# Chunk stage of an RWKV-7 layer: the triangular solution's levels taken for both halves in turn

## The chip, the cores and the metric

The kernel runs on one core of one Trainium2 chip. Its engines each have their own instruction stream: TensorE (PE), VectorE (DVE), ScalarE (ACT), GpSimd (POOL) and SyncE (SP), which issues DMAs. They wait for each other through semaphores. The metric is the device time of one execution in microseconds, the median of several runs.

## What is computed

Two layers of a decoder run for one prompt of 1040 tokens and 32 sample tokens: latent attention, a squared-ReLU MLP, RWKV-7 time mixing, and an MLP again. The change lies in the time mixing of the prompt, which is this recurrence over the tokens, for 16 heads of 64:

```python
def _wkv_step(S, inp):
    r, w, k, v, a, b = inp
    sa = jnp.einsum('bhvk,bhk->bhv', S, a)
    S = S * w[:, :, None, :] + sa[..., None] * b[:, :, None, :] + v[..., None] * k[:, :, None, :]
    return S, jnp.einsum('bhvk,bhk->bhv', S, r)
...
S_T, y = lax.scan(_wkv_step, wkv0.astype(jnp.float32),
                  (tm(r), tm(decay), tm(k), tm(v), tm(-kk), tm(kk * a)))
```

Then each head's output is normalised, a bonus term is added, and it is gated and projected.

## The kernel before

The recurrence is computed in chunks of 128 tokens: chunks 0 to 7 and a tail of 48 columns (16 prompt tokens and 32 sample tokens). Within a chunk the products between tokens form a lower triangular matrix for each head, and the solution of its system is applied to the values. Its inverse is built in levels: DVE inverts the 16-blocks (`low_inverses`), then PE joins pairs of blocks, in levels of 16, 32 and 64. Each level is a first product (matrix by the blocks so far), a copy back to the buffer, and a second product; the level of 64 has a transposition ahead of them. The 16 heads are taken as two halves (d = 0 and 1) of 8.

One chunk on **PE** (`chunk`, with line 1147 at its head): for half 0 the products of B with R and of K with both; the levels of 16, 32 and 64, with other small work as fillers between a level's two products; first sums, then `finals`, which is the solution product (inverse by first sums), the state's change, and the output. The same follows for half 1, with the next chunk's before-keys products (`before_keys`, which need DVE's `b_keys`) between its levels of 16 and 32. `keep_busy` (line 1014) multiplies the identity into a free bank, a product that nobody reads; there are nine of them in a chunk.

**DVE** masks what PE leaves in the banks (`b_with_r`, `k_with_both`, `before_keys`), takes the state (`new_half`), and prepares the next chunk: `sums` is the running sum of the decay, `a_keys` and `b_keys` build the keys, `low_inverses` comes near the end. It also finishes the chunk before: `centre`, `variances`, `scale_outputs`, `gated`.

**ACT** copies blocks to where PE reads them (`spread_16`, `spread_32`: four copies of 32 partitions for each buffer), copies banks back (`take`), and computes square roots, sigmoids and exponents for the next chunk (`norms`, `both_rates`, `decays`, `decays_before`, `key_factors`) and the square root `deviations` for the chunk before.

**POOL** has one queue in this order (`chunk`, line 1755): keys scaled for the next chunk; bonus terms and group norm of the chunk before (three operations, which wait for DVE's `scale_outputs`); `sums_before` for the next chunk (waits for DVE's `sums`; ACT's `decays_before` waits for it); decay times R; bonus; the store of Z.

Every engine runs its queue in order. The two rings of four banks each (`ra`, drained by ACT, and `rv`, drained by DVE) are filled by PE and drained in the same order, so the order of the copies on ACT and DVE is that of PE's products. Chunks 1 to 6 run in a loop of three rounds of two chunks.

Of the kernel before, what the change touches and what calls it, by code (L numbers as in the profile page):

```python
# [18 lines left out]
P = 128  # L19
# [141 lines left out]
def program(nc, A, O):  # L161
    ctx = ExitStack()
    with ctx:
# [180 lines left out]
        X4, X5, W5 = q(512), q(1024), q(1024)  # L344
# [10 lines left out]
        W4 = hx[:, 7168:8192]  # L355
# [25 lines left out]
        values_4 = [X5, W5]  # L381
# [80 lines left out]
        def _(pe):  # L462
# [532 lines left out]
            def turn_b_k(c, w):  # L995

                bk_b.wait(pe, c)
                for src in (Bt, Kt):
# [87 lines left out]
            def level_16(c, d, ma, filler):  # L1086
# [3 lines left out]
                for j in range(8):  # L1090
                    for rows, cols in diagonal(8 * d + j):
                        ins = mm(b[rows, j * 64:(j + 1) * 64], ma[rows, cols], X4[rows, j * 64:(j + 1) * 64], True, True)
                rv.done(ins)
                w4_at = rv.filled.n
                filler()
                if d == 1:
                    keep_busy(rv)
                b = narrow(rv, w4_at)
# [6 lines left out]
            def level_32(c, d, ma, filler):  # L1105
# [7 lines left out]
                w5_at = ra.filled.n  # L1113
                filler()
                xt_b.wait(pe, c, d + 1)
                keep_busy(ra)
                b = narrow(ra, w5_at)
                for j in range(8):
                    for rows, cols in diagonal(j):
                        ins = mm(b[rows, j * 64:(j + 1) * 64], W5[rows, j * 64:(j + 1) * 64], XT[rows, cols], True, True)  # L1120
                ra.done(ins)

            def level_64(d, ma, fillers):

                crossed_at = ra.filled.n
                fillers[2]()
                keep_busy(ra)
                b = narrow(ra, crossed_at)
                for j in range(8):
                    ins = turn(b[0:64, j * 64:(j + 1) * 64], XT[0:64, j * P:j * P + 64], 64)  # L1130
                ra.done(ins)
                turned_at = ra.filled.n
                fillers[0]()
                keep_busy(ra)
                b = narrow(ra, turned_at)
# [4 lines left out]
                w6_at = ra.filled.n  # L1140
                fillers[1]()
                b = narrow(ra, w6_at)
                for j in range(8):
                    ins = mm(b[0:64, j * 64:(j + 1) * 64], XW6[64:P, j * 64:(j + 1) * 64], XT[64:P, j * P + 64:(j + 1) * P], True, True)
                ra.done(ins)

            def chunk(c, par, nth, finish=True, prepare=True, wn=P):
# [15 lines left out]
                def finals(d, taken, stated):  # L1163
# [4 lines left out]
                    for j in range(8):  # L1168
                        ins = mm(b[:, j * RN:(j + 1) * RN], XT[:, j * P:(j + 1) * P],
# [45 lines left out]
                level_16(c, 1, ma, nothing)  # L1215
# [610 lines left out]
        def _(act):  # L1826
# [333 lines left out]
            def tokens(w):  # L2160
                for dst in (Btok, Ktok):
# [19 lines left out]
            def spread_16(c, d):  # L2181

                low_b.wait(act, c)
                if not isinstance(c, int) or c > 0 or d > 0:
                    e32_b.wait(act, c, d)
                signal(quadrants(X4, 64, XE[:, d * 256:(d + 1) * 256]), x4_b)

            def spread_32(c, d):

                e32_b.wait(act, c, d + 1)  # L2190
                signal(quadrants(X5[:, 0:512], 64, XE32), x5_b)
                signal(quadrants(XT, P, XD32), xt_b)

            def take_w_32():
                b = ring.bank()
                for rows in (32, 96):
                    ins = act.copy(heads(W5[:, 0:512], 64)[rows:rows + 32, :, 0:32], heads(b[:, :], 64)[rows:rows + 32, :, 0:32])
                lane.do(ins, ring.drained)

            def take_x_32():  # L2200
                b = ring.bank()
                for rows in (0, 64):
                    ins = act.copy(heads(XT, P)[rows:rows + 32, :, rows + 32:rows + 64], heads(b[:, :], 64)[rows:rows + 32, :, 32:64])
# [9 lines left out]
            def take_x_64():  # L2213
                b = ring.bank()
                lane.do(act.copy(heads(XT, P)[0:64, :, 64:P], heads(b[:, :], 64)[0:64, :, :]), ring.drained)
# [30 lines left out]
            def chunk(c, par, finish=True, prepare=True, wn=P):  # L2246
                if prepare:
                    lora_columns(c + 1, wn)
                tokens(P)
                spread_32(c, 0)  # L2250
                take_w_32()
                bonus_out(P)
                if prepare:
                    square_keys(c + 1, wn)
                take_x_32()
                bonus_factors(par, P)
# [8 lines left out]
                take(P1, P, 512)  # L2265
                take_x_64()
                take(SA, P, 512)
                if prepare:
                    both_rates(c + 1, wn)
                spread_16(c, 1)  # L2270
# [6 lines left out]

# [895 lines left out]
```

How the kernel before makes its waits and increments, by code:

```python
    def bank(self, free=False, ahead=0):  # L110
        n = self.filled.n + ahead
        if n >= len(self.banks) and not free:
            self.eng.wait_ge(self.drained, self.filled.value(len(self.banks) - 1 - ahead))
        return self.banks[n % len(self.banks)]
# [4 lines left out]
    def wait_drained(self, back=0):  # L120
        self.eng.wait_ge(self.drained, self.filled.value(back))
# [8 lines left out]
    def wait(self, eng, chunk, n=None):  # L131
        eng.wait_ge(self.sem, chunk * self.per + (self.per if n is None else n))
# [8 lines left out]
    def bank(self):  # L141
        self.eng.wait_ge(self.filled, self.drained.value(-1))
        return self.banks[self.drained.n % len(self.banks)]
# [12 lines left out]
    def settle(self):  # L157
        self.eng.wait_ge(self.last.sem, self.last.value())
# [289 lines left out]
        def meet(eng, here):  # L448
            here.add(eng.drain())
            here.n += 4
            eng.wait_ge(meet_s, here.n)
# [19 lines left out]
            def apart(semaphore, value):  # L472
                pe.wait_ge(semaphore, value)
                pe.sem_inc(narrow_s, 1)
# [4 lines left out]
            def norm(scratch, n):  # L480
                for at, w in PIECES:
                    sq_t.expect()
                    pe.wait_ge(sq_s, sq_t.n)
                    b = ra.bank()
                    for k in range(n):
                        ins = mm(b[:, 0:w], ones, scratch[:, k, at:at + w], k == 0, k == n - 1)
                    ra.done(ins)
# [1 line left out]
            def sums_at(layer, p, ks, b):  # L490
                w = PIECES[p][1]
                sq_t.expect()
                pe.wait_ge(sq_s, sq_t.n)
                for k in ks:
```

## Time and profile before

| | us |
|---|---|
| median of 3 runs | 3693.97 (3689.30 to 3695.07) |
| the profiled execution | 3694.62 |
| its span on the core | 3692.9 |
| PE busy | 3481.3 (94%) |
| DVE busy | 1734.6 (47%) |
| ACT busy | 976.3 (26%) |
| POOL busy | 582.1 (16%) |

The chunk stage takes some 600 us of the span. In it PE is busy for less than over the whole program, and the waits are read from its timeline. A row of the timeline gives start, duration, engine, line, operation, the tiles written and read, the number of instructions merged into it, and in brackets the idle time before it with what ended it.
### The profile page before, as it was taken

Reading aid. Unit: us, or ns where it says so; the run is one execution under the profiler, and the core shown is the slowest. Engines: PE = TensorE matmul, PEld = TensorE weight load, DVE = VectorE, ACT = ScalarE, POOL = GpSimd, SP = SyncE. Lnnn points to the kernel's source line nnn. Section 1 sums busy time; section 2 is a strip of 40 time slices with the busy share of each in tenths; the row PEclk is TensorE's granted clock in tenths of the full one; section 3 lists DMA queues with packets and bytes.
Section 4 is the critical chain, followed back from the end, with each engine's and each line's share of the span. In section 5 each row is a group of like instructions: output and inputs, shape, how many; then the busy total and the mean of one; then the engine's idle time right before and its main releaser. Section 6 shows DMA issues by size and latency. Waiting matters only on the chain.

```text
span 3692.9 us, 62858 instructions
## 1 busy us (share of the span) xinstructions
PE 3481.3 (94%) x24636; PEld 3069.2 (83%) x24636; DVE 1734.6 (47%) x3220; ACT 976.3 (26%) x1832; POOL 582.1 (16%) x241
## 2 busy tenths in 40 slices
PE   9999998999999999998999788888899999999998
PEld 6667666756999999996899677777785799999998
DVE  3545454214544444446203367667631644444445
ACT  2223333511111111112214255556520211111111
POOL 0000000000211212211222122223220122221111
PEclk9999998999999999999999889999969999999999
DMA  3222121510111111102222101000151111111101
GB/s 101 55 75 59 41 71 44 198 56 34 46 45 45 45 45 45 45 1 93 83 71 102 65 13 41 30 25 24 31 171 35 57 46 45 45 45 45 45 29 48
DMA packets 151723, 207.26 MB, mean 56 GB/s; under 512 B 42670, under 2 KB 126689, under 8 KB 151170
## 3 DMA queue, kind: packets, MB, share of 16 engines
q1 hardware_dynamic: 145506, 185.08, 15.2%
q0 software_dynamic: 6048, 19.73, 1.6%
q8 instruction: 130, 2.13, 0.2%
q14 instruction: 39, 0.32, 0.0%
HBM read 174.39 MB, written 50.82 MB: 61 GB/s over the span
## 4 chain that ended last, share of the span: by engine, by line
PE 66%; PEld 6%; DVE 5%; issue 3%; ACT 1%; DMA 1%; SPq 0%; DVEq 0%; ACTq 0%; PEldq 0%; POOLq 0%; POOL 0%
PE bank L470 64%; PEld bank L470 6%; PE bank L478 2%; DVE hT L2800 1%; DVE arena L2734 1%; DVE arena L2635 1%; SPq L1399 0%; ACT arena L2178 0%; DMA arena<-in_rwkv_a_w 0%; DVE n_lo L2602 0%; DVE arena L2751 0%; DMA arena<-arena 0%; ACT arena L1835 0%; DVE arena L2782 0%; DVE arena L2766 0%
## 5 line engine op out<-in xcount | busy, mean ns | idle before, releaser
L470 PE MATMUL bank<-arena 128*32 128x128 f32 (+15 forms) x8142 | 1174.2, 340 | 95.6 <-DVE hT L2800 26.5
L470 PEld LDWEIGHTS bank<-arena 128*128 128x128 f32 (+7 forms) x8142 | 837.5, 180 | 410.2 <-issue 122.1
L2433 DVE TENSOR_TENSOR hT<-hT,bank 128x384 f32<-128x384 f32 (+1 forms) x816 | 425.7, 526 | 501.9 <-PE bank L470 501.5
L470 PE MATMUL bank<-u_hi,dn_hi 128*128 128x384 f32 (+1 forms) x1536 | 494.9, 326 | 12.9 <-DVE hT L2433 8.3
L470 PE MATMUL bank<-u_lo,dn_hi 128*128 128x384 f32 (+1 forms) x1536 | 496.1, 327 | 0.0
L470 PE MATMUL bank<-n_hi,up_hi 128*128 128x384 f32 (+1 forms) x1536 | 489.6, 325 | 2.2 <-ACT arena L2019 2.2
L470 PE MATMUL bank<-n_lo,up_hi 128*128 128x384 f32 (+1 forms) x1536 | 489.5, 325 | 0.0
L1835 ACT COPY arena<-bank 128x512 f32<-128x512 f32 (+15 forms) x573 | 261.2, 491 | 856.5 <-PE bank L470 598.8
L1672 POOL TENSOR_TENSOR up_lo<-arena,up_hi 128x2048 fp32r<-128x2048 f32 x32 | 148.0, 4624 | 1559.9 <-ACT up_hi L2003 1559.9
L470 PE MATMUL bank<-u_hi,dn_lo 128*128 128x384 f32 (+1 forms) x1536 | 375.2, 326 | 0.0
L2635 DVE TENSOR_TENSOR arena<-arena 128x384 f32<-128x384 f32 (+1 forms) x192 | 163.9, 854 | 435.4 <-ACT arena L2019 435.4
L470 PEld LDWEIGHTS bank<-u_hi,dn_hi 128*128 128x128 f32 x1536 | 289.4, 188 | 15.4 <-DVE hT L2433 8.9
L470 PEld LDWEIGHTS bank<-n_hi,up_hi 128*128 128x128 f32 x1536 | 289.5, 188 | 2.9 <-ACT arena L2019 2.5
L470 PEld LDWEIGHTS bank<-u_lo,dn_hi 128*128 128x128 f32 x1536 | 289.8, 189 | 0.3
L470 PEld LDWEIGHTS bank<-n_lo,up_hi 128*128 128x128 f32 x1536 | 289.3, 188 | 0.1
L470 PE MATMUL bank<-n_hi,up_lo 128*128 128x384 f32 (+1 forms) x1536 | 282.4, 325 | 1.2 <-POOL up_lo L1672 1.2
L470 PEld LDWEIGHTS bank<-u_hi,dn_lo 128*128 128x128 f32 x1536 | 271.6, 189 | 0.0
L470 PEld LDWEIGHTS bank<-n_hi,up_lo 128*128 128x128 f32 x1536 | 256.1, 188 | 1.5 <-POOL up_lo L1672 1.5
L2019 ACT ACTIVATE arena<-bank 128x384 f32<-128x384 f32 (+1 forms) x192 | 89.6, 469 | 591.3 <-PE bank L470 584.2
L1672 POOL TENSOR_TENSOR dn_lo<-arena,dn_hi 128x2048 fp32r<-128x2048 f32 x32 | 147.4, 4606 | 617.5 <-ACT dn_hi L2009 617.5
L2009 ACT ACTIVATE dn_hi<-arena 128x2048 fp32r<-128x2048 f32 x32 | 61.4, 1920 | 649.9 <-PE bank L470 643.9
L470 PE MATMUL bank<-arena,hT 64*64 64x64 f32 (+3 forms) x2432 | 170.5, 255 | 47.1 <-ACT arena L2178 25.8
(207 smaller groups left out, 3948.6 us busy)
## 6 DMA issues: line engine op xcount, KB each, us to landing
arena<-in_ffn_w_up SPq DMA_DIRECT2D x32, 1024.0 KB, 5.6
arena<-in_ffn_w_down SPq DMA_DIRECT2D x32, 1024.0 KB, 7.7
arena<-past_scratch SPq DMA_DIRECT2D x32, 640.0 KB, 8.1
past_scratch<-in_cache_kv_latent SPq DMA_DIRECT2D x128, 128.0 KB, 2.4
hidden_scratch<-hT SPq DMA_DIRECT2D x1, 4288.0 KB, 13.1
past_scratch<-in_cache_k_rope SPq DMA_DIRECT2D x128, 32.0 KB, 2.1
arena<-in_rwkv_w_r SPq DMA_DIRECT2D x4, 1024.0 KB, 8.0
r_scratch<-arena POOLq DMA_DIRECT2D x8, 512.0 KB, 5.7
```

Of the source, the lines that this page charges most:

```text
L470: return pe.matmul(out, lhsT, rhs, start=first, stop=last, skip_group_check=group)
L478: return pe.transpose(out, src, ident[0:rows, 0:rows])
L1672: lo_t.add(pool.tensor_tensor(lo[:, :, :], raw[:, :, :], hi[:, :, :].bitcast(F32), ALU.subtract))
L1835: lane.do(act.copy(dst, b if view is None else view(b)), ring.drained)
L2009: lane.do(act.activation(dn_hi[:, :, :], w_dn[par][:, :, :], ACT.Copy), hi_t)
L2019: lane.do(act.activation(relu[(u_t.n - 1) % 4][:, 0:w], b[:, 0:w], ACT.Relu), ring.drained)
L2433: lane.do(dve.tensor_tensor(hT[:, k, at:at + w], hT[:, k, at:at + w], b[:, 0:w], ALU.add), ring.drained)
L2635: lane.do(dve.tensor_tensor(r, r, r, ALU.mult))
L2734: lane.do(dve.tensor_tensor(out, a, b, op))
L2800: lane.do(dve.tensor_tensor(dst.rearrange("p (h z w) -> p h z w", h=heads, z=2)[:, :, z, :], b[:, 0:heads * n].rearrange("p (h w) -> p h w ...
```

## The change

On PE all levels of both halves now stand ahead of all sums, step by step in turn: the first product of a level of half 0, other work or a step of half 1, the second product of half 0, and so on. Half 1 keeps only its products of B and K, its first sums and its solution behind half 0's. For this the buffers X4 and XT exist twice; X5 and W5 lose an unused half. Five of the nine unread products go: one is left ahead of the level of 32, two in `finals`, and one stands ahead of half 1's first sums. The chunk now begins with the first product of the level of 16.

```diff
 (PE)
+                level_16_first(c, 0, ma)
                 r_b.wait(pe, c)
                 b_with_r(0, ar)
+                level_16_second(0)
+                level_16_first(c, 1, ma)
                 bk_b.wait(pe, c)
                 k_with_both(0, 0, ar)
                 k_with_both(0, 1, ar)
-                level_16(c, 0, ma, lambda: turn_b_k(c, P))
-                level_32(c, 0, ma, lambda: bonus_sums(c, P))
-                bonus_at = ra.filled.n - 1
+                level_16_second(1)
+                keep_busy(ra)
+                level_32_first(c, 0, ma)
+                turn_b_k(c, P, (Bt,))
+                level_32_second(c, 0)
+                bonus_sums(c, P)
+                bonus_at = ra.filled.n
+                level_32_first(c, 1, ma)
+                turn_b_k(c, P, (Kt,))
+                level_64_turned(0)
+                level_32_second(c, 1)
+                level_64_first(0, ma)
+                level_64_turned(1)
+                level_64_second(0)
+                level_64_first(1, ma)
                 v_in[par].wait(pe, nth)
-                level_64(0, ma, [when(prepare, lambda: key_sums(c + 1, wn)), lambda: first_sums(0), lambda: turn_bonus(P, bonus_at)])
+                first_sums(0)
+                if prepare:
+                    key_sums(c + 1, wn)
+                level_64_second(1)
+                turn_bonus(P, bonus_at)
                 finals(0, when(prepare, lambda: rates(c + 1, wn, 0)), when(prepare, lambda: (rates(c + 1, wn, 1), key_scales(c + 1, wn))))
 
                 b_with_r(1, ar)
                 k_with_both(1, 0, ar)
                 k_with_both(1, 1, ar)
-                level_16(c, 1, ma, nothing)
+                keep_busy(ra)
+                rv.wait_drained()
+                first_sums(1)
                 if wn == TAIL:
                     before_keys_tail(AR[1 - par])
                 elif prepare:
                     before_keys(c + 1, AR[1 - par])
-                level_32(c, 1, ma, when(finish, lambda: gates(c - 1, P)))
-                level_64(1, ma, [nothing, lambda: first_sums(1), nothing])
-                finals(1, when(finish, lambda: turn_z(c - 1, P, Y[1 - par])), nothing)
+                finals(1, when(finish, lambda: gates(c - 1, P)), nothing)
+                if finish:
+                    turn_z(c - 1, P, Y[1 - par])
...
 (ACT)
-                tokens(P)
                 spread_32(c, 0)
+                spread_turned(0)
                 take_w_32()
+                tokens(P, (Btok,))
+                spread_32(c, 1)
+                take_x_32(0)
                 bonus_out(P)
+                spread_turned(1)
+                take_w_32()
+                tokens(P, (Ktok,))
...
+                take_x_64(1)
                 if finish:
                     squares(c - 1, P, Y[1 - par])
-                take_turned()
-                take_w_64()
+                bonus_factors(par, P)
+                take(SA, P, 512)
                 if prepare:
                     norms(c + 1, wn)
+                    both_rates(c + 1, wn)
                 if finish:
                     deviations(c - 1, P)
...
-                take(Y[par][:, 512:1024], P, 512)
-                signal(act.drain(), y_b)
                 if wn == TAIL:
                     spread_tail()
                 elif prepare:
                     spread_16(c + 1, 0)
+                    spread_16(c + 1, 1)
...
 (DVE)
+                level_16(0)
                 b_with_r()
+                blocks_32(c, 0)
+                level_16(1)
                 k_with_both(0)
                 k_with_both(1)
...
-                if finish:
-                    scale_outputs(c - 1, P, Y[1 - par])
                 new_half(0)
                 if prepare:
                     normed_keys(c + 1, wn)
                     sums(c + 1, wn, wn == TAIL)
+                if finish:
+                    scale_outputs(c - 1, P, Y[1 - par])
...
                 if prepare:
                     a_keys(c + 1, 1 - par, wn)
-                level_16(1)
-                if prepare:
                     b_keys(c + 1, wn)
-                blocks_32(c, 1)
```

POOL's code is as it was. The changed file has 31 more lines ahead of DVE's functions and 2 to 27 ahead of the others, so a line's number differs there: DVE's 2925 becomes 2956, for one.

Three places in the built order of a chunk of the loop follow. On PE at the chunk's head, before (products of B with R are 128x128, of K with both 128x256, the level of 16 is 64x64 and 64x32; what a row waits for stands in brackets):

```order
L114 ISA [waits r_ready]
L470 MATMUL bank<-arena 128x128 [waits v_drained]
L470 MATMUL bank<-arena 128x128 x7
L114 REGISTER_ALU [waits b_k_ready]
L470 MATMUL bank<-arena 128x256 [waits v_drained]
```

and now:

```order
L476 ISA [waits spread_16]
L472 MATMUL bank<-arena,hT 64x64 [waits v_drained]
L472 MATMUL bank<-arena,hT 64x64 x15
L132 REGISTER_ALU
L114 REGISTER_ALU [waits r_ready]
L472 MATMUL bank<-arena 128x128 [waits v_drained]
```

The level of 16, which waits for ACT's spread of the low inverses, has come ahead of the products of B with R.

On DVE around the taking of half 0's state, before (2925 scales the earlier outputs, 2946 and 2734 take the state, 2766 norms the keys, 2751 to 2755 are the sums):

```order
L2923 RECIPROCAL arena<-arena 128x16 [waits deviations]
L158 REGISTER_ALU
L2925 TENSOR_TENSOR arena<-arena 128x1024 [waits dve_order]
L143 REGISTER_ALU
L2946 TENSOR_TENSOR arena<-bank,table 128x512 [waits v_filled]
```

and now, with the same operations as 2977, 2780 to 2784, 2954 and 2956:

```order
L2977 TENSOR_TENSOR arena<-bank,table 128x512 [waits v_filled]
...
L2780 SCALAR_TENSOR_TENSOR arena<-arena 128x1024 [waits decay_rates]
L158 REGISTER_ALU
L2782 COPY arena<-arena 128x8 [waits dve_order]
L158 REGISTER_ALU
L2784 TENSOR_TENSOR arena<-arena 128x1024 [waits dve_order]
L2954 RECIPROCAL arena<-arena 128x16 [waits deviations]
L158 REGISTER_ALU
L2956 TENSOR_TENSOR arena<-arena 128x1024 [waits dve_order]
```

The scaling of the earlier outputs has moved from ahead of the state to behind the sums.

On ACT at the chunk's end, before (1835 copies a bank, 2178 spreads):

```order
L1835 COPY arena<-bank 128x512 [waits a_filled]
L132 REGISTER_ALU [waits low_inverses]
L2178 COPY arena<-arena 32x8x32 [waits blocks_of_32]
L2178 COPY arena<-arena 32x8x32 x3
L2116 ISA
```

and now (1862 and 2205):

```order
L143 REGISTER_ALU
L1862 COPY arena<-bank 128x512 [waits a_filled]
L2205 COPY arena<-arena 32x8x32 [waits low_inverses]
L2205 COPY arena<-arena 32x8x32 x3
L2205 COPY hT<-arena 32x8x32 [waits low_inverses]
L2205 COPY hT<-arena 32x8x32 x3
```

Both halves are spread at the chunk's end, behind the copies of Z, where half 1 was spread in the middle of the chunk that uses it.

## Rows read from the trace of the kernel before

**Rows 1.** The page's first line.

```profile
span 3692.9 us, 62858 instructions
```

**Rows 2.** Busy time by stretch: length, each engine's busy us (records), clock, DMA.

```profile
core 0: us, PE busy (x) PEld busy (x) DVE busy (x) ACT busy (x) POOL busy (x), PEclk, DMA share, GB/s
2095.70:2174.10 78.40, 68.30 (x739) 60.03 (x739) 45.40 (x77) 39.25 (x87) 12.78 (x6) 0.83 0.05 15
...
2545.90:2620.20 74.30, 64.63 (x753) 55.81 (x753) 51.83 (x87) 42.80 (x93) 19.68 (x10) 0.91 0.08 21
```

**Rows 3.** Timeline of chunk 5, PE: start, us, engine, line, operation, tiles, count, [idle before].

```profile
2466.00 4.60 PE L470 MATMUL bank<-arena 64*128 64x128 f32 x32 [1.96 <-issue]
...
2477.65 1.15 PE L470 MATMUL bank<-arena,hT 64*64 64x64 f32 x32 [3.02 <-ACT arena L2178]
...
2479.30 0.70 PE L470 MATMUL bank<-table 128*128 128x256 f32 x2
...
2489.81 3.51 PE L470 MATMUL bank<-arena 128*128 128x64 f32 x34
...
2509.88 1.80 PE L470 MATMUL bank<-arena,hT 64*64 64x32 f32 x32 [2.51 <-DVE hT L2831]
...
2512.45 3.78 PE L470 MATMUL bank<-arena 64*128 64x128 f32 x32 [0.77 <-DVE arena L2782]
...
2517.55 1.99 PE L470 MATMUL bank<-arena 128*128 128x512 f32 x6
...
2529.03 2.00 PE L470 MATMUL bank<-arena 128*128 128x64 f32 x16
...
2538.17 2.03 PE L470 MATMUL bank<-arena 64*128 64x128 f32 x24
```

**Rows 4.** The same timeline, DVE: scaling, state, masks, a keys, b keys.

```profile
2488.62 1.22 DVE L2925 TENSOR_TENSOR arena<-arena 128x1024 f32<-128x1024 f32 x1
...
2495.64 2.76 DVE L2734 TENSOR_TENSOR arena<-arena 128x512 f32<-128x512 f32 x2
...
2503.19 3.79 DVE L2800 TENSOR_TENSOR hT<-bank,arena 128x512 f32<-128x512 f32 x6
...
2507.09 2.04 DVE L2772 SCALAR_TENSOR_TENSOR arena<-arena 128x1024 f32<-128x1024 f32 x1
...
2511.09 1.22 DVE L2782 TENSOR_TENSOR arena<-arena 128x1024 f32<-128x1024 f32 x1
```

**Rows 5.** The same timeline, POOL: group norm's first and third operation, sums before.

```profile
2489.92 2.35 POOL L1744 TENSOR_TENSOR arena<-arena 128x1024 f32<-128x1024 f32 x1 [23.25 <-DVE arena L2925]
...
2494.78 2.35 POOL L1748 TENSOR_TENSOR arena<-arena 128x1024 f32<-128x1024 f32 x1
...
2503.35 2.37 POOL L1739 TENSOR_TENSOR arena<-arena 128x1024 f32<-128x1024 f32 x1 [6.22 <-DVE arena L2755]
```

**Rows 6.** The same timeline: gated outputs, low inverses' first and last operation, spread.

```profile
2520.08 1.34 DVE L2933 TENSOR_TENSOR arena<-arena,bank 128x512 f32<-128x512 f32 x3
...
2521.57 1.06 DVE L2852 STREAM_TRANSPOSE arena<-arena 128x512 f32<-128x512 f32 x1
...
2534.16 1.07 DVE L2899 STREAM_TRANSPOSE arena<-arena 128x512 f32<-128x512 f32 x1
...
2539.05 1.65 ACT L2178 COPY arena<-arena 32x256 f32<-32x256 f32 x4 [0.18 <-issue]
```

**Rows 7.** The same timeline, ACT: two spreads, squares of outputs, exponent of sums before.

```profile
2475.61 3.31 ACT L2178 COPY arena<-arena 32x256 f32<-32x256 f32 x8 [1.25 <-DVE arena L2838]
...
2482.47 1.05 ACT L2229 ACTIVATE arena<-arena 128x1024 f32<-128x1024 f32 x1
...
2505.78 1.06 ACT L2134 ACTIVATE arena<-arena 128x1024 f32<-128x1024 f32 x1
```

**Rows 8.** Busy time by stretch, behind the chunks and behind chunk 6's first wait.

```profile
2701.30:2772.80 71.50, 68.86 (x940) 63.32 (x939) 23.77 (x28) 11.20 (x20) 23.66 (x20) 0.50 0.57 193
...
2547.60:2554.40 6.80, 5.52 (x78) 4.36 (x80) 1.71 (x3) 4.53 (x11) 0.00 (x0) 0.50 0.00 0
```

More of the change, by code:

```diff
@@ L993, in _, with turn_b_k @@
             mark["chunks_a"], mark["chunks_v"] = ra.filled.n, rv.filled.n
-            def turn_b_k(c, w):
+            def turn_b_k(c, w, sources=(Bt, Kt)):
                 bk_b.wait(pe, c)
-                for src in (Bt, Kt):
+                for src in sources:
                     for half in range(2):
@@ L1091, in level_16, with level_16_second @@
                     for rows, cols in diagonal(8 * d + j):
-                        ins = mm(b[rows, j * 64:(j + 1) * 64], ma[rows, cols], X4[rows, j * 64:(j + 1) * 64], True, True)
+                        ins = mm(b[rows, j * 64:(j + 1) * 64], ma[rows, cols], X4[d][rows, j * 64:(j + 1) * 64], True, True)
                 rv.done(ins)
[L1094 to L1098, printed above, removed]
+                drained_at["w4", d] = rv.filled.n
+            def level_16_second(d):
+                b = narrow(rv, drained_at["w4", d])
                 for j in range(8):
@@ L1139, in level_64, with level_64_second @@
                 ra.done(ins)
-                w6_at = ra.filled.n
-                fillers[1]()
-                b = narrow(ra, w6_at)
+                drained_at["w6", d] = ra.filled.n
+            def level_64_second(d):
+                b = narrow(ra, drained_at["w6", d])
                 for j in range(8):
-                    ins = mm(b[0:64, j * 64:(j + 1) * 64], XW6[64:P, j * 64:(j + 1) * 64], XT[64:P, j * P + 64:(j + 1) * P], True, True)
+                    ins = mm(b[0:64, j * 64:(j + 1) * 64], XW6[64:P, j * 64:(j + 1) * 64], XTs[d][64:P, j * P + 64:(j + 1) * P], True, True)
                 ra.done(ins)
@@ L2158, in spread_tail, with tokens @@
                 act.drain().then_inc(xt_tail_s, 1)
-            def tokens(w):
-                for dst in (Btok, Ktok):
+            def tokens(w, dsts=(Btok, Ktok)):
+                for dst in dsts:
                     for half in range(2):
@@ L2183, in spread_16, with spread_turned @@
                 low_b.wait(act, c)
-                if not isinstance(c, int) or c > 0 or d > 0:
-                    e32_b.wait(act, c, d)
-                signal(quadrants(X4, 64, XE[:, d * 256:(d + 1) * 256]), x4_b)
+                signal(quadrants(X4[d], 64, XE[:, d * 256:(d + 1) * 256]), x4_b)
             def spread_32(c, d):
                 e32_b.wait(act, c, d + 1)
-                signal(quadrants(X5[:, 0:512], 64, XE32), x5_b)
-                signal(quadrants(XT, P, XD32), xt_b)
+                signal(quadrants(X5, 64, XE32), x5_b)
+            def spread_turned(d):
+                signal(quadrants(XTs[d], P, XD32), xt_b)
             def take_w_32():
@@ L2211, in take_w_64, with take_x_64 @@
                 lane.do(act.copy(XW6[64:P, :], b[64:P, :]), ring.drained)
-            def take_x_64():
+            def take_x_64(d):
                 b = ring.bank()
-                lane.do(act.copy(heads(XT, P)[0:64, :, 64:P], heads(b[:, :], 64)[0:64, :, :]), ring.drained)
+                lane.do(act.copy(heads(XTs[d], P)[0:64, :, 64:P], heads(b[:, :], 64)[0:64, :, :]), ring.drained)
             def key_factors(c, w):
@@ L2276, in chunk @@
                     key_factors(c + 1, wn)
-                spread_32(c, 1)
-                take_w_32()
+                take(P1, P, 512)
+                take(SA, P, 512)
                 if wn == TAIL:
@@ L2830, in level_16 @@
                 b = ring.bank()
-                lane.do(dve.tensor_tensor(heads(W4[:, 0:512], 64), heads(b[:, :], 64),
+                lane.do(dve.tensor_tensor(heads(W4, 64), heads(b[:, :], 64),
                                           mix("siblings_16").unsqueeze(1).broadcast_to([P, 8, 64]), ALU.mult), ring.drained)
             def blocks_32(c, d):
+                if d == 1:
+                    xt_b.wait(dve, c, 1)
                 b = ring.bank()
@@ L3018, in _ @@
             lane.settle()
-            for t in (X4, X5[:, 0:512], W5[:, 0:512], XT):
+            for t in (*X4, X5, W5, *XTs):
                 lane.do(dve.memset(t, 0.0))
```

79 lines of the change are left out of this document (37 added, 42 removed).

## The prediction

> **What bounds the kernel now.** The profiled execution took 3694.6 us for a span of 3692.9 us [rows 1]; the median of the runs shown is 3694.0, so the sum below is made against 3694.6 and 0.6 is taken off at the end. The change touches only the chunk stage, so the first view is the table by stretch, cut where the first half's 32-blocks are made in each chunk [rows 2]: chunk 0 takes 78.4 us and the six steady chunks run from 2174.1 to 2620.2, 446.1 / 6 = 74.35 us each. In the last of them TensorE (PE) is busy for 64.6 of 74.3 us, at a mean granted clock of 0.91.
>
> The second view is the timeline of one steady chunk, chunk 5, on PE [rows 3]. It has three parts. **Part a** runs from the first product of B with R to the first half's solution product, 2466.00 to 2489.81, 23.8 us; its one large wait is the 3.02 us ahead of the 32-step's first product, which ends when ACT has spread the blocks. The rows of 128x256 products of the table are the unread products: 0.70 us for its two records, about 0.63 from start to start. **Part b** runs to the next chunk's before-keys products, 2489.81 to 2512.45, 22.6 us, with a wait of 2.51 for the second half's masked W4. **Part c** runs to the next chunk's first product, 2512.45 to 2538.17, 25.7 us.
>
> The third view is what the other engines do in part b [rows 4, 5]: DVE takes the state, norms the keys and sums the decay; POOL starts its subtraction (sums before) at 2503.35, the moment DVE's last sum ends, and is free for it because its three operations of the group norm ran from 2489.92 to 2497.13. The fourth view is the end of the low inverses [rows 6]: DVE runs them from 2521.57 to 2535.23, 13.7 us, and ACT spreads them only from 2539.05, after it has copied the output out. The low inverses have 3.8 us to spare there.
>
> **The change part by part.**
>
> *Unread products.* Nine a chunk become four: 5 x 0.63 = 3.15 us less PE work [rows 3]. What they covered are the waits of each level; the cover is now the other half's step.
>
> *Part a, now with both halves' levels.* From 23.8 I take 1.4, because its first 32 records ran at the low clock level (4.60 us where the same kinds take some 3.1 later: 2.03 for 24 of them, and the last eight as much again as those of their kind) [rows 3], then the 3.0 wait and some 0.6 of short waits, and two unread products (1.3). I add seven level steps of the second half, about 1.0 each (1.15 for 32 records, of which 0.07 overlaps; the half-sized ones less), 7.0. New waits: ACT now spreads for both halves, 3.31 for eight copies [rows 7], and copies W5 and the tokens between, so that the second half's X5 is about 1.0 late and its XT about 1.0; three takes of the 64-step cost 0.7 together. Ahead of the solution PE waits for every earlier bank, and the bonus factors now stand on ACT behind the squares of the earlier outputs (1.05 [rows 7], with a copy of 0.3 and themselves): 1.5. Together 4.2; bounds 0 (all covered) and 7 (twice the first half's old waits). Part a: 23.8 - 1.4 - 3.6 - 1.3 + 7.0 + 4.2 = 28.7 us.
>
> *Part b.* The second half's levels leave it, but DVE's order changes: the scaling of the earlier outputs is now behind the sums, and **POOL's order does not change**. Its group norm waits for that scaling, and the sums before are queued behind the group norm. So from the solution product: the sums are ready after 13.5 us now (2503.35 - 2489.81) [rows 3, 5], 13.0 after the change, since the two adds of the new state, 2.76 us while POOL runs [rows 4], should take about half as much alone, less what the square root now costs ACT ahead of the rates. Then the scaling, 1.22 and a small reciprocal, 1.45 [rows 4]; the group norm, 7.2 [rows 5]; the sums before, 2.4 [rows 5]; ACT's exponent, 1.06 [rows 7]; the a keys, 2.04, and the b keys, 2 x 1.22 [rows 4]; five hand-overs of 0.1. 13.0 + 1.45 + 7.2 + 2.4 + 1.06 + 2.04 + 2.45 + 0.5 = 30.1 us, against 22.6. Behind the exponent on ACT wait the key factors and the copy-out of the second half's first sums; behind the b keys PE waits, with all its other work of this stretch (second half's masks and first sums) done some 8 us earlier.
>
> *Part c.* Before, the second half's levels filled PE while DVE made the low inverses. Now PE has only before-keys, the solution, gates, state, output and Z. The chunk that follows begins with the first level of 16, which needs the low inverses spread. The chain: before-keys 2.0 (3.78 at the low level [rows 3]), an unread product 0.6, solution 2.0, gates 2.0 [rows 3], since DVE's gated outputs stand ahead of its low inverses and need the gates; gated outputs 1.34, low inverses 13.7, one spread of four copies 1.65 [rows 6], hand-overs 0.7. Sum 24.0. (By the other branch, solution, its copy, the copies of the diagonals, it comes to the same.) PE's own work there is about 14 us, so it idles for some 9.5.
>
> *The chunk.* 28.7 + 30.1 + 24.0 = 82.8 us at the full clock. The low level costs steady chunks about 5 us now: at a mean of 0.91 [rows 2] it holds for 0.18 x 74 = 13 us, some 10 of them work that takes twice as long. After the change there are two long waits a chunk instead of four of 1 to 3 us; I keep 5, with bounds 0 and 10. So 87.8, or 13.4 more than 74.35; bounds 8.4 and 18.4. Six chunks: +80.
>
> *The ends.* Chunk 0 has no earlier outputs, so no detour over POOL, but its levels wait for the low inverses, which B with R did not, and 1536 more columns are cleared: +1 (-4 to +6). Chunk 7 has the full group norm and the full low inverses, with a narrow tail behind: +7 (4 to 13). Sum +88: 3694.6 + 88 - 0.6 = **3782 us**. The bounds: 3694.6 + 50 - 0.6 = 3744 and 3694.6 + 129 - 0.6 = 3823.
>
> **The rivals.**
>
> *PE's clock stays low (3859).* For it: right behind the waits of 3.0 us the level is low for a whole row of 6.8 us with PE 5.5 busy, and once, behind the chunks, it stays at 0.50 for 71.5 us with PE 68.9 busy [rows 8]. So being busy did not bring it back there, and the change takes away unread products. Against it: in the steady chunks no low stretch is longer than 6.8. Price: part a has some 24.5 us of work, which would take twice as long; half of the seven chunks so is +11 a chunk, 77 us more than the forecast. The Trainium skill's page "TensorE: Matmul & The Clock Gate", in its section on HAM oscillation, describes a kernel whose engine waits between short bursts and starts each burst slow, every time round. By that rule the two long waits would cost more than the four short ones; the trace agrees so far as the row behind the 3.0 wait is at 0.50.
>
> *The detour over POOL is hidden (3737).* If the sums before did not wait for the group norm, the a keys would start when DVE's six masks end, 3.79 [rows 4] behind the scaling, and part b would be 7.0 shorter. The end of part c would still hold the next chunk: 80.8 a chunk, 6 x 6.4 + 1 + 4 = +43. Against it: the order of POOL, which stands.
>
> *Faster: the low inverses hide too (3656).* Then PE alone sets the chunk: 64.6 busy - 3.15 + about 7 of waits = 68.5, 6 less in seven chunks, -38 us in all with the ends. This is the purpose that the order of the levels could serve: all narrow steps cover each other. It decides where PE's work behind before-keys (14) reaches the chain of part c (24.0): ten us would have to go from that chain, and the POOL detour as well. Nothing in rows 4 to 6 shortens by that much.
>
> *No change.* The built order shows the moves on PE, ACT and DVE, so that it does nothing is out; that gains and losses cancel within 0.2%, about what a measurement of this kernel can tell from no change, needs the second rival and a clock that loses nothing.
>
> **How the numbers follow.** Forecast 0.70, low clock 0.10, hidden detour 0.12, faster 0.05, no change 0.03. Slower by over 0.2%: 0.92; within: 0.03; faster: 0.05. The forecast's own bounds are 3744 to 3823; the range reaches down to the hidden detour and a little towards the low clock, 3735 to 3835, and leaves out about 2 in 10.
>
> **What would show it.** The steady chunk at 86 to 90 us instead of 74.35. PE with a wait of about 8 us ahead of the before-keys products, ended by DVE's b keys, and one of about 9 ahead of the first product of a level of 16, ended by ACT's spread. POOL's sums before starting right behind its third group-norm operation. No wait of 3 us ahead of the first half's 32-step, and only short ones in the levels. The forecast is wrong if the sums before start at the end of DVE's sums, if the spread of 16 does not end the wait at the chunk's top, or if the granted clock in part a is near one half.

## The result, and the profile after

| | before | after |
|---|---|---|
| median, us | 3692.87 | 3796.18 |
| profiled execution, us | 3694.6 | 3797.64 |
| its span, us | 3692.9 | 3795.9 |
| steady chunk, us | 74.35 | 89.86 |

The change makes the kernel slower: the ratio is 1.0281, with a 95% interval of 1.0268 to 1.0294. The profiled executions stand 103.0 us apart. First the table by stretch, cut at the same DVE operation as in [rows 2]: the six steady chunks of the kernel before in one row, and behind it those of the kernel after with its chunk 0. The columns are length, busy time of PE, PE's weight load, DVE, ACT and POOL (records), granted clock, DMA share, GB/s.

```profile
2174.10:2620.20 446.10, 386.19 (x4518) 333.20 (x4518) 312.85 (x517) 257.12 (x558) 123.43 (x60) 0.92 0.09 29
```

```profile
2094.64:2169.10 74.46, 55.83 (x729) 50.16 (x725) 44.88 (x78) 38.69 (x87) 13.60 (x6) 0.88 0.05 16
...
2169.10:2708.23 539.13, 383.58 (x4462) 343.92 (x4462) 314.47 (x517) 263.58 (x564) 124.72 (x60) 0.82 0.08 23
```

The six chunks are 93.0 us longer, and PE's busy time in them is about the same: 383.6 against 386.2. Idle time is length less busy, 155.55 against 59.91, 95.6 more. Busy time stood almost still although five products a chunk are gone (6 x 3.15 = 18.9): 16.3 us, 2.7 a chunk, came back. The clock accounts for it: in all stretches of the six chunks at a granted clock of 0.50 taken together, PE is busy for 106 us now and was for 64 (8.8 us a chunk lost at half speed against 5.4; the difference is some 21 us). Chunk 0 is 3.9 us shorter, what lies ahead of it 1.1; chunk 7 and all behind it, 15.0 longer (3795.9 - 2708.2 against 3692.9 - 2620.2).

Where PE idles is in the timeline of a steady chunk after, the counterpart of [rows 3]. It is chunk 4, from 2435.24 to 2525.02 (the expectations of the first and third experiment call it chunk 5): start, us, engine, line, operation, tiles, count, idle before it and what ended that.

```profile
2435.24 1.97 PE L472 MATMUL bank<-arena,hT 64*64 64x64 f32 x32 [12.98 <-ACT arena L2205]
...
2452.48 1.15 PE L472 MATMUL bank<-arena,hT 64*64 64x64 f32 x32 [1.27 <-ACT arena L2205]
...
2467.37 3.11 PE L472 MATMUL bank<-arena 128*128 128x64 f32 x18 [1.19 <-ACT arena L1862]
...
2499.72 3.47 PE L472 MATMUL bank<-arena 64*128 64x128 f32 x32 [8.98 <-DVE arena L2811]
...
2525.02 1.97 PE L472 MATMUL bank<-arena,hT 64*64 64x64 f32 x32 [10.61 <-ACT arena L2205]
```

The wait of 3.0 us ahead of the first half's 32-step is down to 1.27. Two others have come: 8.98 ahead of before-keys (the same in all six chunks), ended by the b keys, and 12.98 and 10.61 at the heads of chunks 4 and 5 (9.6 to 13.1 from chunk 2 to chunk 7), ended by the spread of the low inverses. The first has its chain on the other engines.

```profile
2481.43 1.23 DVE L2784 TENSOR_TENSOR arena<-arena 128x1024 f32<-128x1024 f32 x1
...
2482.86 1.22 DVE L2956 TENSOR_TENSOR arena<-arena 128x1024 f32<-128x1024 f32 x1
...
2484.16 2.36 POOL L1771 TENSOR_TENSOR arena<-arena 128x1024 f32<-128x1024 f32 x1 [55.46 <-DVE arena L2956]
...
2489.04 2.35 POOL L1775 TENSOR_TENSOR arena<-arena,std 128x1024 f32<-128x1024 f32 x1
...
2491.34 2.34 POOL L1766 TENSOR_TENSOR arena<-arena 128x1024 f32<-128x1024 f32 x1
...
2493.72 1.06 ACT L2161 ACTIVATE arena<-arena 128x1024 f32<-128x1024 f32 x1 [8.45 <-POOL arena L1766]
...
2494.80 2.27 DVE L2801 SCALAR_TENSOR_TENSOR arena<-arena 128x1024 f32<-128x1024 f32 x1 [7.01 <-ACT arena L2161]
```

L2784 is the last of DVE's sums, L2956 scales the earlier outputs, L1771 and L1775 are the group norm's first and third operation, L1766 the sums before, L2161 ACT's exponent and L2801 the a keys. The sums before start right behind the third operation of the group norm, 7.2 us after its first and 8.7 after the end of DVE's sum, where in [rows 5] they started the moment that sum was ready.

The second wait has a part that the kernel before does not show in its steady chunks. Here are the low inverses ahead of the 12.98 us wait: their two 512-element products, and POOL's first two operations for the next chunk (keys scaled, bonus terms).

```profile
2423.70 1.02 DVE L2914 TENSOR_TENSOR arena<-arena 128x512 f32<-128x512 f32 x1
...
2424.88 1.97 POOL L1742 TENSOR_TENSOR arena<-arena,prm 128x1024 f32<-128x1024 f32 x1
...
2425.47 4.17 DVE L2914 TENSOR_TENSOR arena<-arena 128x512 f32<-128x512 f32 x1
...
2426.74 1.95 POOL L1760 TENSOR_TENSOR std<-std,arena 128x1024 f32<-128x1024 f32 x1
```

These are two products of one shape; the first takes 1.02 us, the second 4.17 (3.8 to 5.3 in three of the six chunks, 1.07 or 1.08 in the other three). The second ends at 2429.64, 0.95 behind the end of POOL's second operation (2428.69): nearly its own length. So it did its work when POOL had done. Before the change POOL's bonus terms waited for ACT until the low inverses were done (2538.97 in chunk 5); now nothing holds them there. The Trainium skill's page "SBUF — State Buffer", section on SBUF's two separate sides, says that a VectorE instruction with two SBUF inputs and a GpSimd instruction that reads SBUF share a port pair, which one holds for its whole length while the other stands. The row agrees, and shows that DVE stood through two POOL operations in a row.

The granted clock in three stretches of chunk 4 (the first begins in the wait ahead of it):

```profile
2433.40:2444.70 11.30, 9.46 (x122) 8.68 (x124) 5.08 (x9) 5.72 (x16) 0.00 (x0) 0.50 0.01 1
2492.50:2502.70 10.20, 2.98 (x28) 2.99 (x30) 5.59 (x5) 4.60 (x10) 3.49 (x2) 0.50 0.01 2
2468.60:2475.40 6.80, 6.80 (x39) 6.45 (x38) 0.95 (x1) 5.33 (x12) 0.00 (x0) 0.50 0.01 2
```

Behind each long wait, and behind the 1.19 us wait ahead of the solution, PE works at 1.2 GHz: 9.46 + 2.98 + 6.80 = 19.2 us of work, of which half, 9.6, is lost. Between the head's stretch and the solution's, in the levels (2444.70 to 2468.60), the clock is full.

### The profile page after: what moved, and what is told of

Read it like the earlier page. It is cut to its first block, busy times and chain, and to the rows that moved or that the text cites. A ratio compares the mean times of both kernels' runs of the same rounds, so it can differ in the third digit from the quotient of the medians.

```text
span 3795.9 us, 62671 instructions
## 1 busy us (share of the span) xinstructions
PE 3465.6 (91%) x24556; PEld 3072.2 (81%) x24556; DVE 1739.3 (46%) x3222; ACT 983.1 (26%) x1839; POOL 584.2 (15%) x241
## 4 chain that ended last, share of the span: by engine, by line
PE 57%; issue 10%; PEld 6%; DVE 4%; POOL 2%; ACT 1%; DMA 1%; SPq 0%; DVEq 0%; ACTq 0%; PEldq 0%; POOLq 0%
PE bank L472 56%; PEld bank L472 6%; PE bank L480 2%; DVE arena L2664 1%; SPq L1426 0%; POOL arena L1771 0%; POOL arena L1773 0%; POOL arena L1775 0%; DVE arena L2801 0%; POOL arena L1766 0%; DMA arena<-in_rwkv_a_w 0%; DVE n_lo L2631 0%; ACT arena L1862 0%; DVE arena L2763 0%; DMA arena<-arena 0%
## 5 line engine op out<-in xcount | busy, mean ns | idle before, releaser
L472 PE MATMUL bank<-arena 128*32 128x128 f32 (+16 forms) x8142 | 1182.2, 342 | 149.9 <-DVE arena L2811 58.6
L472 PEld LDWEIGHTS bank<-arena 128*128 128x128 f32 (+7 forms) x8142 | 854.0, 183 | 459.6 <-issue 174.6
L1862 ACT COPY arena<-bank 128x512 f32<-128x512 f32 (+14 forms) x573 | 261.4, 489 | 848.7 <-PE bank L472 622.7
L472 PE MATMUL bank<-arena,hT 64*64 64x64 f32 (+3 forms) x2176 | 157.8, 254 | 115.4 <-ACT arena L2205 111.9
L472 PEld LDWEIGHTS bank<-arena,hT 64*64 64x64 f32 (+2 forms) x2176 | 144.8, 168 | 128.5 <-issue 128.3
```

Of the source, the lines that this page charges most:

```text
L472: return pe.matmul(out, lhsT, rhs, start=first, stop=last, skip_group_check=group)
L1862: lane.do(act.copy(dst, b if view is None else view(b)), ring.drained)
```

## The experiments

Three sets, each with seven runs of the kernel before beside it, whose medians are 3694.7, 3690.9 and 3693.1 us. An experiment's interval reaches 6 to 12 us to either side, so a difference of some 8 us between two experiments is not settled by the times alone. "Six chunks" is the stretch from chunk 1 to the start of chunk 7, cut as above. "Low work" is PE's busy time in all stretches of the six chunks at a granted clock of 0.50 taken together: 64 us before the change, 106 after.

**POOL's order alone.**

```diff
+                if prepare:
+                    sums_before(c + 1, wn)
                 if finish:
                     group_norm(c - 1, P, Y[1 - par], vt[1 - par])
-                if prepare:
-                    sums_before(c + 1, wn)
```

> The changed kernel with one edit: POOL's sums before stand ahead of its group norm. Theory (the detour over POOL is on the path): in the changed kernel's chunk 5 DVE's masks end at 2487.8 and its a keys start at 2494.8, so 7.0 us of each of the six steady chunks go, and some 4 of chunk 7: about 3750 us. The wait ahead of the before-keys products falls from 9.0 to about 2, and the one at the chunk's head stays near 10. Rival (the narrow levels and the low clock are the cause, and the detour only fills a wait that something else ends): 3790 or more, with a wait of the same length ended by something else.

Measured: 3792.0 us (ratio 1.0274, 1.0249 to 1.0300), which its interval does not part from the changed kernel. The expectation failed: the time is the rival's, but the wait, 6.00 us now, is still ended by the b keys. Its timeline in one chunk, POOL and DVE, and PE's before-keys:

```profile
2478.46 2.36 POOL L1766 TENSOR_TENSOR arena<-arena 128x1024 f32<-128x1024 f32 x1 [53.99 <-DVE arena L2784]
2478.58 3.33 DVE L2956 TENSOR_TENSOR arena<-arena 128x1024 f32<-128x1024 f32 x1
...
2487.90 3.25 DVE L2763 TENSOR_TENSOR arena<-arena 128x1024 f32<-128x1024 f32 x1
...
2491.18 3.25 DVE L2811 TENSOR_TENSOR arena<-arena 128x1024 f32<-128x1024 f32 x1
...
2494.56 3.78 PE L472 MATMUL bank<-arena 64*128 64x128 f32 x32 [6.00 <-DVE arena L2811]
```

The sums before do start as DVE's sum ends. But the scaling beside them takes 3.33 us instead of 1.22, and the group norm, now later, lies beside the keys, where two products take 3.25 each. Three operations lose 6.1 us of the 7.2 gained in order: from the end of DVE's sum to before-keys it is 16.2 us, against 17.1. A queue's order was undone, and the price went to the neighbour.

**The scaling early.** Deviations on ACT next to the norms (not shown), the scaling on DVE ahead of the new state:

```diff
+                if finish:
+                    scale_outputs(c - 1, P, Y[1 - par])
                 new_half(0)
...
-                if finish:
-                    scale_outputs(c - 1, P, Y[1 - par])
```

> The changed kernel with one part undone: the scaling of the earlier outputs is on DVE ahead of the state again, and its square root on ACT next to the other one, ahead of the sigmoids. Theory (the detour over POOL comes from this move): as when POOL's order is turned, about 3750 us, since POOL's group norm then ends at about the time of the sums; one table load of 1.28 us a chunk goes from ACT as well, beside other work. Rival (the narrow levels and the low clock): 3790 or more.

Measured: 3761.2 us (1.0178, 1.0145 to 1.0211), 35 less than the changed kernel: the theory held in place, and was 11 us out in size. The wait ahead of before-keys is all but gone (0.91), the head's is not.

```profile
2463.75 4.20 DVE L2764 TENSOR_TENSOR arena<-arena 128x512 f32<-128x512 f32 x2
...
2482.28 2.06 PE L472 MATMUL bank<-arena 64*128 64x128 f32 x32 [0.91 <-DVE arena L2812]
...
2506.47 1.97 PE L472 MATMUL bank<-arena,hT 64*64 64x64 f32 x32 [10.92 <-ACT arena L2205]
```

The detour was the cause of that wait. That it gave 35 and not the 46 expected has two reasons in the rows, which no run parts: the two adds of the state, now beside the group norm, take 4.20 us (1.42 in chunk 4 of the changed kernel), and the low work is 125 us, against 106.

**Twelve unread products ahead of before-keys, and twelve at the chunk's end.**

```diff
+                for _ in range(12):
+                    keep_busy(ra)
```

> The changed kernel with 12 unread products (7.6 us at full clock) in each of the two long waits, behind the second half's first sums and at the chunk's end; nothing else is changed. Theory: both waits stay, but the low clock that follows them goes. In the changed kernel's chunk 5 the level was low for 3.0 us of work behind the first and 9.4 behind the second; half of that is 6 us a chunk: about 3755 us. Rival (the clock costs nothing that is on the path): 3796 or, if the products get in the way, more.

Measured: 3789.5 us (1.0257, 1.0226 to 1.0289), not parted from the changed kernel by its interval. The expectation failed.

```profile
2504.71 5.34 PE L472 MATMUL bank<-table 128*128 128x256 f32 x24
2517.66 1.97 PE L472 MATMUL bank<-arena,hT 64*64 64x64 f32 x32 [7.61 <-ACT arena L2210]
```

Twelve products last 5.3 us and leave 7.6 of the wait behind them: PE starts the next chunk slow as before, and the low work only falls from 106 to 93 us. So the run says little of the clock's price; it says that the ends of the waits do not hang on PE.

**The kernel before without five of its nine unread products, and without four.** In `level_16` the one of the second half; in `level_64` both, in both halves. The second run keeps the first of these.

```diff
-                if d == 1:
-                    keep_busy(rv)
...
-                keep_busy(ra)
                 b = narrow(ra, crossed_at)
...
-                keep_busy(ra)
                 b = narrow(ra, turned_at)
```

> The kernel before with five of its nine unread products a chunk taken out (the one of half 1's level of 16 and both of each level of 64), no order changed. Theory (they cover waits): the waits that stand behind them grow by as much, and the low clock comes a little more often: 3693 to 3705 us. Rival (each costs its own time on the path): 8 chunks x 3.15 us less, 3668 us.

> The kernel before without the four unread products of its two 64-steps (a chunk has five instead of nine), the one between the second half's products of 16 kept. Theory: the long low stretches that came when all five were taken out begin in the 64-step of the second half, so these four are what keeps the clock there: 3745 to 3765. Rival: the one in the wait of 2.5 us is what counted: 3685 to 3705.

Measured: 3762.1 us without five (1.0195, 1.0164 to 1.0226), 3755.2 without four (1.0179, 1.0162 to 1.0197). For the first, both theories failed: with nothing else changed, products that nobody reads are worth 67 us. For the second, the theory held: the four of the 64-steps alone are worth 62. The table by stretch of the first (six chunks, then one stretch), and its timeline ahead of that stretch:

```profile
2163.53:2663.63 500.10, 425.51 (x4458) 381.49 (x4458) 302.51 (x517) 257.32 (x558) 123.27 (x60) 0.80 0.08 25
...
2510.90:2527.96 17.06, 17.06 (x96) 16.12 (x95) 2.57 (x4) 7.57 (x16) 7.04 (x3) 0.50 0.00 1
```

```profile
2508.28 0.61 PE L478 MATMUL bank<-table,arena 64*64 64x64 f32 x8 [0.59 <-ACT arena L2199]
...
2510.40 1.53 PE L470 MATMUL bank<-arena,hT 64*64 64x64 f32 x16 [0.94 <-ACT arena L1831]
```

Six chunks are 54 us longer: PE's busy time rises by 39 us with fewer products in it, idle time by 15. The low work is 192 us, against 64 (175 without four): the loss goes through the clock. Two waits under a microsecond stand ahead of a stretch of 17 us at 1.2 GHz, with PE busy all through. In the kernel before the same two are 0.24 and 0.31, the rest of each taken by an unread product, and no low stretch in its steady chunks is longer than 6.8. Such a stretch of 17 us follows eight of the twelve 64-steps of the six chunks; in the other four the waits are as long (0.93 and 0.76 at 2468.90 and 2470.26) and it does not come. So the open waits make it likely but do not decide it alone, and no run tells the open wait from the missing product itself.

**The five put back into the changed kernel's levels.**

```diff
+                keep_busy(ra)
                 level_32_second(c, 0)
```

and the same ahead of `level_64_turned(0)`, `level_32_second(c, 1)`, `level_64_turned(1)` and `level_64_first(1, ma)`.

> The changed kernel with the five unread products put back into its levels (ahead of both halves' second 32-step products, both turned 64-steps and the second half's first 64-step products). Theory: the low clock of the changed kernel comes from its two long waits (9.0 us ahead of before-keys, 10 to 13 us at the chunk's head), where these five products don't stand, so the time stays: 3790 to 3808 (five times 0.63 us a chunk, partly in the short waits of the levels). Rival: they are missed in the levels as they were in the kernel before, where taking them out cost 67 us: PE's work at the low level falls from 17.7 to about 10 us a chunk and the time to about 3770.

Measured: 3807.2 us (1.0319, 1.0298 to 1.0339). The theory held: there they cost 11 us and give nearly nothing, with a low work of 101 us against 106. That the other half's steps already do there what these products do in the order before is the likely reason; it was not tested by itself.

**The chunk's head as before.** B with R and the first K products ahead of the first level, on PE (shown) and DVE, with three unread products in the place that the K products left:

```diff
-                level_16_first(c, 0, ma)
                 r_b.wait(pe, c)
                 b_with_r(0, ar)
+                bk_b.wait(pe, c)
+                k_with_both(0, 0, ar)
+                level_16_first(c, 0, ma)
+                k_with_both(0, 1, ar)
                 level_16_second(0)
                 level_16_first(c, 1, ma)
-                bk_b.wait(pe, c)
-                k_with_both(0, 0, ar)
-                k_with_both(0, 1, ar)
+                for _ in range(3):
+                    keep_busy(rv)
                 level_16_second(1)
```

> The changed kernel with the head of the chunk as it was: B with R and the first pair of K products ahead of the first half's level of 16, on PE and on DVE; three unread products stand in for the cover of the second half's step. Theory: the low inverses and their spread set the head, and what is put ahead of the first level runs inside the wait: the wait of 10 to 13 us falls to about 6, and since the steps of 16 have less cover, by about 1 to 1.5 us a chunk, the chunk gains 2.5 to 3.5 us: 3770 to 3782. Rival: B with R and the K products were already covered (they fill DVE's steps between the levels), so that the wait only moves: 3790 to 3800.

Measured: 3800.1 us (1.0287, 1.0260 to 1.0314). The theory failed; as the rival had it, the wait only moved:

```profile
2610.50 0.66 DVE L2979 TENSOR_TENSOR arena<-bank,table 128x512 f32<-128x512 f32 x1
...
2611.21 2.08 PE L472 MATMUL bank<-arena 64*128 64x256 f32 x8 [10.25 <-DVE arena L2979]
```

The K products wait for a bank that holds the second half's state. DVE empties it (L2979) behind the low inverses in its own queue. B with R, which found its banks free, does run ahead (1.16 us from 2599.80); what needs the next bank from DVE gains nothing by standing ahead.

**Low inverses 3.6 us shorter** (their last doubling is left out, `for size in (4,):`, so the solution's values differ).

> The changed kernel with the low inverses left short by their last doubling (the 8x8 off-diagonal block is not computed, four DVE operations of 3.6 us together a chunk), so the values of the solution differ from the reference's. Theory: in the changed kernel the low inverses are on the path from before-keys to the next chunk's first level, so the time falls by them, seven times 3.6 = 25 us: about 3770 (3765 to 3775). Rival: another chain ends beside it (solution, output, Z), so that little of it shows: 3788 to 3796.

Measured: 3754.5 us (1.0162, 1.0142 to 1.0183). They are on the path. It gave 42 and not 25: the product left out is the one that stood beside POOL, and the low inverses, 15.1 us in the mean of the six chunks after the change, now take between 8.2 and 9.9, some 6 less, which is 42 us in seven chunks.

**POOL's two operations held.**

```diff
             def chunk(c, par, finish=True, prepare=True, wn=P):
+                e32_b.wait(pool, c, 1)
```

> The changed kernel with POOL's first two operations for the next chunk (keys scaled, bonus terms) held until DVE has added the first half's 32-blocks. Theory: these two stretch DVE's low inverses, which take 13.3 to 16.6 us a chunk in the changed kernel (15.1 in the mean of six) against 13.66 before, because one 512-element product stands 4 to 5 us beside them instead of 1.0; kept apart, the low inverses fall to about 13.7 and, being on the path, take 1.4 us a chunk with them: 3784 to 3789. Rival: the two operations then stand beside DVE's masks of the levels, and the time stays: 3793 to 3800.

Measured: 3788.0 us (1.0256, 1.0235 to 1.0276), 8 less, as the theory had it. The two intervals overlap a little, but the slowest of its runs (3788.6) is below the fastest of the changed kernel (3794.2), and its six chunks are 8.0 us shorter (531.1).

```profile
2506.08 1.07 DVE L2915 TENSOR_TENSOR arena<-arena 128x512 f32<-128x512 f32 x1
...
2519.56 1.90 POOL L1742 TENSOR_TENSOR arena<-arena,prm 128x1024 f32<-128x1024 f32 x1 [14.08 <-DVE arena L2870]
```

The product takes 1.07 us again, and the low inverses 13.4 to 13.5 in every steady chunk.

**The changed order with all three mended**: early scaling, POOL held, twelve products at the chunk's end.

> The changed kernel with its three costs mended together: the scaling of the earlier outputs ahead of the new state (it gave 35 us alone), POOL's two operations held (as in the run beside it), and twelve unread products at the chunk's end (some 7 us with the others). Theory: what is left is the head of the chunk, so the order stays slower than the kernel before: 3735 to 3755. Rival: with the waits gone the levels of both halves pay, and it comes to 3694 or less.

Measured: 3734.3 us (1.0116, 1.0099 to 1.0133), just under the theory's span. The head of the chunk remains (4.6 us of wait behind the fill in chunk 5), PE's low work is 116 us against 64 in the kernel before, and the order still loses.

**The kernel before with more unread products.** Five ahead of `level_32`'s first products in the first half, five instead of one in `level_16`'s second half; then two more each in three small waits.

```diff
                 if d == 1:
-                    keep_busy(rv)
+                    for _ in range(5):
+                        keep_busy(rv)
...
+                if d == 0:
+                    for _ in range(5):
+                        keep_busy(ra)
                 apart(x5_b.sem, c * x5_b.per + d + 1)
```

> The kernel before with more unread products: five ahead of the first half's first 32-step products (the wait of 3.0 us) and five instead of one ahead of the second half's second 16-step products (the wait of 2.5 us). Theory: the low level in the kernel before follows these two waits (10.3 us of PE work a chunk at the low level); filled with products, most of it goes, 3 to 4 us a chunk: 3665 to 3675. Rival: the clock's drop has other causes or the products delay the work behind them as much: 3690 to 3705.

> The kernel before with the unread products of the two large waits (3667.9 so) and two more in each of three small waits (ahead of B with R, 1.7 us; between the second half's K products, 1.1; ahead of before-keys, 1.5). Theory: 3.2 us of PE work a chunk are left at the low level, all behind these waits; without them 1.5 us a chunk less: 3655 to 3662. Rival: the products end later than the waits and push the work behind them: 3668 to 3680.

Measured: 3667.9 us for the first (0.9945, 0.9926 to 0.9964), which beats both kernels, as its theory had it; 3675.8 for the second (0.9958, 0.9941 to 0.9975), in its rival's span. The two intervals overlap: the second is no better, and not shown to be worse. In the first, five products in the wait of 3 us, and the six chunks; then the six chunks of the second:

```profile
2452.58 2.42 PE L470 MATMUL bank<-table 128*128 128x256 f32 x10
2455.58 1.15 PE L470 MATMUL bank<-arena,hT 64*64 64x64 f32 x32 [0.57 <-ACT arena L2182]
```

```profile
2164.31:2593.30 428.99, 391.00 (x4627) 336.98 (x4628) 313.60 (x517) 256.81 (x558) 123.47 (x60) 0.98 0.09 30
```

```profile
2170.26:2603.87 433.61, 405.19 (x4699) 344.10 (x4700) 312.61 (x517) 256.86 (x558) 123.47 (x60) 0.99 0.09 29
```

In a row five products take 2.42 us, so nine more a chunk are 6 x 9 x 0.48 = 26 us of work; PE's busy time rises by only 5, and the rest is the clock, 0.98 against 0.92: the low work falls from 64 to 19 us, of which half is 22. Idle falls by 22. The next six products a chunk bring the low work to 10 us, the clock to 0.99, and busy time up by 14: little was left to win back, and their own time shows.

## Why the prediction was right, and where its steps missed

- **The forecast held**: slower, 3796.2 inside 3735 to 3835, 14 above the 3782; a steady chunk of 89.86 against 87.8.
- **The detour over POOL** held in place and cause, shown by the second experiment. Group norm, sums before, exponent and a keys measure 7.2, 2.34, 1.06 and 2.27 us. What missed stands ahead of them: DVE's sums are ready 15.3 us after the solution starts, not 13.0. PE's work there is at the low level for 6.8 us; in the two of the six chunks where it is so for 3.4, the sums are ready after 13.7.
- **The rival "detour hidden" was mispriced.** "7.0 shorter" holds for no edit tried: POOL's order alone gives 4 us in all, the early scaling 35 where the prediction's difference was 45. In both, operations of DVE and POOL that now lie side by side take part of the gain.
- **The chunk's head** held: the wait is ended by ACT's spread, and shorter inverses shorten the kernel. Missed was "low inverses 13.7": they are 13.3 to 16.6 now, and keeping POOL's moved operations away from them is worth 8 us.
- **"I keep 5" for the low level failed**: it costs 8.8 in the mean of the six chunks and 9.6 in chunk 4, inside the bounds of 0 to 10. The other terms were some 2.6 too high in chunk 4: without the low level, part a measures 32.1 - 4.7 = 27.4 (28.7 forecast), b 32.35 - 3.4 = 28.9 (30.1) and c 25.3 - 1.5 = 23.8 (24.0). What is left of the two is 2 us a chunk, so the forecast's closeness is in part luck: two misses of opposite sign.
- **The unread products** were costed at 3.15 us of work and the cover of waits. For the changed kernel that is near enough (putting five back costs 11 us). But the step was not thought through: in the order before, five taken out of the levels are worth 67 us, through the clock. For that edit alone the same reasoning expected 3693 to 3705, and it came to 3762.
- **The clock rival** has its place (a chunk starts at 1.2 GHz behind the head's wait), not its price: in chunk 4 it holds for 9.5 us of part a's work, not for all of it. The Trainium skill's page "TensorE: Matmul & The Clock Gate", section on HAM oscillation, describes a kernel that starts each burst slow behind a wait; the row at 0.50 behind the wait of 12.98 us agrees. But shorter waits cost more here: in the order before, waits of under a microsecond without their unread products added 128 us of low work in six chunks (64 to 192), where the changed order added 42 (64 to 106).
- **The ends** sum to 10 where 8 was forecast, with both terms off: chunk 0 is 3.9 shorter (forecast 1 longer, bound -4), what lies ahead of it 1.1 shorter, and from chunk 7 on it is 15.0 longer (7, bound 13). That last one lies outside its bounds; its cause was not tested and stays open.

## What to carry to other kernels

Before an edit takes out work that nobody reads, take it out alone in the old order and look at the granted clock: its price stands in other rows than its own. When a reorder brings operations of DVE and POOL side by side, price them side by side; a queue's order can be mended and the time stay. Filling half of a long wait gave nothing here that is clear of noise, filling two short ones almost to their end gave 23 us. Before moving work into a wait, ask which queue empties its banks.

## What the runs showed of the hardware

That short waits can cost as much by the clock as long ones. In the kernel before without five unread products, two waits of 0.59 to 0.95 us stand in each 64-step; eight of twelve such steps were followed by 17 us at half clock, and PE's low work rose from 64 to 192 us in six chunks. In the changed kernel two waits of 9 to 13 us a chunk stand beside a low work of 106. Whether the open wait or the missing product counts is not shown. And the size of what POOL does to its neighbour on DVE: an operation of 1.02 us took 4.17, one of 1.22 took 3.33 and one of 1.23 took 3.25, each two to three microseconds more.
